# A hybrid decoder block on eight cores: x normalised amid the first projections, the units of the state-space groups interleaved, and the rows of cumulative sums fetched one chunk earlier

## The diff under test

The head is dissolved into the first attention step. SP loads first the identity (128 of the 1,280 constant columns) and the norm weight as four rows, then x in the order of blocks 8 to 15, 0 to 7 into four buffers; positions and the other constants come after the fourth block. PE spreads the norm weight over the partitions with four matmuls (`pick`), DVE keeps it (`nw_b`) and scales x by 1/rms and weight in one operation; ACT moves the transposed block out of PSUM. The angles are computed on 128 partitions by 256 positions in nine short operations after the fourth block, ACT takes three sines, stores them in DRAM and reads them back in the shape of the tables from its own queue. `first_step` writes the order: blocks 0 to 7 with the gate path's unit `za(0,0)` amid them, then units `za(0,1)`, `za(1,0)`, `za(1,1)`, q, q, k, k, each with one or two blocks of x, then four more k/v pieces. The gate units of head blocks 0 and 1 leave the steps g = 1. POOL's second and third weight tile wait for x blocks 5 and 7.

In the state-space groups the units come as B, B, C, x, x, gate, x, x, x, x, z, x, z, x, z, z; `csb_dma` is issued for chunk q + 2 at `f1(q)`; POOL issues tile i + 3 at the unit after the last use of tile i.

```diff
 def sp_program(SP, m, ev):
+    SP.dma_start(out=m.cst[:, 0:128], in_=m.cst_d[:, 0:128])
+    SP.dma_start(out=m.nw_row[0:4, :], in_=m.nw_d[:, :])
+    for n in range(NB):
+        if n >= 4:
+            SP.wait_ge(*ev.at("x scaled", n - 4))
+        SP.dma_start(out=m.xin[n % 4], in_=m.x[XORD[n] * 128:(XORD[n] + 1) * 128, :])
...
             csb_dma(0, 0)
+            csb_dma(0, 1)
         elif it[0] == "f1":
             _, g, c = it
-            nx = g * 8 + c + 1
+            nx = g * 8 + c + 2
...
 def act_program(A, m, ev):
+        elif kind == "xe":
+            A.wait_ge(*ev.at("xT", n))
+            A.activation(out=m.xnT[:, :, t0:t0 + 128], in_=bank(4 + 2 * (n % 2), 2)..., func=AF.Copy)
+            if n == 3:
+                A.wait_ge(*ev.at("angle"))
+                for j, row, sign in ((0, 0, 1.0), (1, 1, -1.0), (2, 1, 1.0)):
+                    ins = A.activation(out=m.turns[:, j, :], in_=m.tf[:, row, :], func=AF.Sin, ...)
...
 def dve_program(V, m, ev):
-        V.tensor_scalar(out=m.xsb[tb % 2], in0=m.xin[tb % 2], scalar1=rs, scalar2=None, op0=ALU.mult)
-        V.tensor_tensor(out=m.xnT[:, :, tb * 128:(tb + 1) * 128], in0=bank(...), in1=nwT..., op=ALU.mult)
-        table_step(tb)
+            V.scalar_tensor_tensor(out=m.xsb[n % 3], in0=m.xin[n % 4], scalar=rs, in1=m.nw_b, op0=ALU.mult, op1=ALU.mult)
+            if n == 3:
+                angles()
...
 def ssd_plan():
-            units = [("conv", g, 4, 0), ("conv", g, 4, 1)] + [("conv", g, i, h) for i in range(4) for h in range(2)]
-            units += [("conv", g, 5, 1), ("gate", 8 + g)] + [("z", g, wt, q) for q in range(2) for wt in range(2)]
+            units = [("conv", g, 4, 0), ("conv", g, 4, 1), ("conv", g, 5, 1), x[0], x[1], ("gate", 8 + g), x[2], x[3], x[4], x[5], z[0], x[6], z[1], x[7], z[2], z[3]]
```

More of the change, by code:

```diff
@@ L278, in attn_plan @@
         first.append(len(slots))
-        slots += [[u] for u in attn_units(*st)]
+        if st != (0, 2):
+            slots += [[u] for u in attn_units(*st)]
     first.append(len(slots))
@@ L290, in attn_plan @@
                 slots[b + 4].append(("s5", hb, g, i))
-    out = []
+    out = first_step()
     for sl in slots:
@@ L367, in ssd_plan @@
             if g < 8:
-                if 2 <= s <= 11:
+                if s >= 2 and units[s - 2][0] == "conv" and units[s - 2][2] != 5:
                     out.append(("tr",) + units[s - 2][1:])
-                if s in (5, 7, 9, 11):
-                    out.append(("hist", g, (s - 5) // 2))
+                if s >= 3 and units[s - 3] in x[::2]:
+                    out.append(("hist", g, units[s - 3][2]))
                 if g == 0 and s in (1, 2):
@@ L382, in ssd_plan @@
                 out.append(("f1", g, 0))
-            if g < 8 and 1 <= s <= 11:
+            if g < 8 and s >= 1 and units[s - 1][0] == "conv":
                 out.append(("silu",) + units[s - 1][1:])
@@ L931, in act_program @@
     bank, cst = m.bank, m.cst
-    A.wait_ge(*ev.at("cst"))
-    for tb in range(NB):
-        A.wait_ge(*ev.at("xin", tb))
-        if tb >= 2:
-            A.wait_ge(*ev.at("xT", tb - 2))
-        A.activation(out=m.xsb[tb % 2], in_=m.xin[tb % 2], func=AF.Square, accum_out=m.stat[:, tb:tb + 1]).then_inc(*ev.sig("x_squared", "x squared", tb))
-        rs = m.stat[:, 16 + tb:17 + tb]
-        A.wait_ge(*ev.at("x mean", tb))
-        A.activation(out=rs, in_=rs, func=AF.Sqrt).then_inc(*ev.sig("x_root", "x root", tb))
@@ L1214, in dve_program @@
[L1214 to L1218 removed]
+    V.wait_ge(*ev.at("ident"))
+    V.tensor_copy(out=m.pick[0:4, :, :], in_=cst[0:4, 0:4].unsqueeze(2).to_broadcast([4, 4, 128])).then_inc(*ev.sig("row_pickers", "pick"))
+    V.tensor_copy(out=m.cbf[:, 0:128], in_=cst[:, 0:128])
@@ L1510, in pool_program @@
     for i in range(WI["dt",] + 3):
+        if i in (1, 2):
+            P.wait_ge(*ev.at("xin", 2 * i + 3))
         w_dma(i)
+    used = {WLASTUSE[i]: i for i in WLASTUSE}
+    free = WI["dt",]
     for it in PLAN:
-        if it in FIRST:
-            w_dma(FIRST[it] + 2)
+        if it[0] in ("conv", "gate", "z"):
+            if free is not None:
+                w_dma(free + 3)
+            free = used.get(("halo mm", it[1]) if it[0] == "conv" and it[2] == 5 else ("proj",) + it)
         if it[0] == "f1":
```

239 lines of the change are left out of this document (151 added, 88 removed).

## What the kernel has to compute

```python
xn = rms_norm(x, norm_w)                     # (2048 tokens, 2048)
q, k, v, z_attn, z_ssd, xbc, dt_raw, gate_logits = split(xn @ w_in)
q, k = partial_rope(q, pos), partial_rope(k, pos)
attn = dilated_mixture_attention(q, k, v)    # 3 groups of heads, merged by softmax weights
y_attn = (attn * silu(z_attn)) @ w_attn_br
ssd = ssd_mixer(xbc, z_ssd, dt_raw, ...)     # conv, chunked scan of 128 tokens, 8 groups
y_ssd = ssd @ w_ssd_br
gates = sigmoid(gate_logits + gate_b)
merged = gates[0] * y_attn + gates[1] * y_ssd
out = rms_norm(x + merged @ w_out, final_norm_w)
```

## Baseline

| | |
|---|---|
| median of 3 runs (lowest to highest) | 2864.47 us (2864.35 to 2875.57) |
| profiled execution | 2863.66 us |
| its span on the slowest core (core 5) | 2862.6 us |
| spans of the eight cores | 2828.6 to 2862.6 us |
| PE busy | 2499.0 us (87%) |
| DVE busy | 1635.8 us (57%) |
| ACT busy | 1257.0 us (44%) |
| POOL busy | 325.1 us (11%) |
| mean granted clock of TensorE, core 5 | 0.964 |

### One profiled run, no edit

One profiled execution on the slowest core, in us unless ns is written; L12 is line 12 of the kernel. 1 busy time (PEld: TensorE's weight loads), 2 busy tenths in 40 slices (PEclk: granted clock), 3 DMA queues, 4 the chain that ended last, 5 costly groups with the idle time before them and its releaser, 6 DMA issues.

```text
span 2862.6 us, 45957 instructions; the slowest of 8 cores (2828.6 to 2862.6 us)
## 1 busy us (share of the span) xinstructions
PE 2499.0 (87%) x16226; PEld 1469.5 (51%) x16226; DVE 1635.8 (57%) x2208; ACT 1257.0 (44%) x2515; POOL 325.1 (11%) x317
## 2 busy tenths in 40 slices
PE   1299988988988998999899888989898969999998
PEld 1266665664655564464546464645454534444443
DVE  4646557558466654539596867777786825211133
ACT  2213433333333345448576767666675735200012
POOL 0000000000000001001111111111111112233310
PEclk9999999999999999999999999999999989999999
DMA  6312432343341348242535243434343479867674
GB/s 178 122 30 54 84 64 49 73 70 63 68 81 45 65 65 136 35 84 54 100 60 90 59 87 73 80 73 78 82 78 74 86 160 138 162 119 133 119 164 144
DMA packets 206207, 255.87 MB, mean 89 GB/s; under 512 B 120544, under 2 KB 164064, under 8 KB 191456
## 3 DMA queue, kind: packets, MB, share of 16 engines
q0 software_dynamic: 131472, 130.30, 31.7%
q1 hardware_dynamic: 74512, 122.64, 14.2%
HBM read 348.19 MB, written 35.00 MB: 134 GB/s over the span
## 4 chain that ended last, share of the span: by engine, by line
PE 57%; DVE 19%; DMA 10%; issue 10%; ACT 3%; DVEq 1%; SPq 1%; POOL 0%; ACTq 0%; POOLq 0%
PE ps L618 20%; PE ps L653 10%; PE ps L667 9%; PE ps L781 8%; DVE arena L1377 6%; PE ps L902 3%; DMA arena<-CSd 3%; PE ps L678 2%; DMA Gd<-arena 1%; DMA xnT<-w_o 1%; DMA Std<-arena 1%; DVE arena L1351 1%; DMA arena<-Std 1%; DVE arena L1244 1%; PE ps L634 1%
## 5 line engine op out<-in xcount | busy, mean ns | idle before, releaser
L618 PE MATMUL ps<-xnT,wbf 128*128 128x512 bf16 x4352 | 993.0, 388 | 12.1 <-DVE arena L1328 9.2
L618 PEld LDWEIGHTS ps<-xnT,wbf 128*128 128x128 bf16 x4352 | 428.3, 100 | 532.5 <-issue 64.1
L653 PE MATMUL ps<-xnT,wbf 128*128 128x512 bf16 (+1 forms) x2048 | 440.0, 374 | 27.8 <-DVE arena L1244 24.8
L1377 DVE SCALAR_TENSOR_TENSOR arena<-arena,cst_s 128x1024 f32<-128x1024 f32 x264 | 344.2, 1304 | 38.0 <-ACT arena L1057 19.3
L653 PEld LDWEIGHTS ps<-xnT,wbf 128*128 128x128 bf16 x2048 | 193.7, 99 | 252.8 <-issue 41.7
L667 PE MATMUL ps<-wbf,xnT 128*128 128x256 bf16 x2368 | 277.7, 280 | 22.5 <-DVE arena L1244 22.4
L667 PEld LDWEIGHTS ps<-wbf,xnT 128*128 128x128 bf16 x2368 | 256.7, 124 | 38.0 <-issue 24.0
L1501 POOL DMA_DIRECT2D wbf<-wt x145 | 111.9, 772 | 1429.6 <-PE ps L653 646.7
L781 PE MATMUL ps<-wbf,xnT 128*128 128x256 bf16 x2048 | 229.8, 274 | 0.1
L781 PEld LDWEIGHTS ps<-wbf,xnT 128*128 128x128 bf16 x2048 | 199.7, 98 | 25.9 <-issue 1.8
L1258 DVE TENSOR_TENSOR arena<-ps,arena 128x512 f32<-128x512 f32 (+1 forms) x96 | 65.9, 687 | 257.4 <-PE ps L710 257.2
(11 more groups left out here) (163 smaller groups left out, 3076.1 us busy)
## 6 DMA issues: line engine op xcount, KB each, us to landing
wbf<-wt POOLq DMA_DIRECT2D x88, 1024.0 KB, 8.9
arena<-CSd SPq DMA_DIRECT2D x64, 512.0 KB, 4.6
wbf<-wt POOLq DMA_DIRECT2D x56, 512.0 KB, 7.5
arena<-x SPq DMA_DIRECT2D x24, 1024.0 KB, 5.9
Od<-arena SPq DMA_DIRECT2D x64, 128.0 KB, 2.4
arena<-Od SPq DMA_DIRECT2D x32, 256.0 KB, 2.8
Gd<-arena SPq DMA_DIRECT2D x32, 256.0 KB, 4.6
arena<-Gd SPq DMA_DIRECT2D x32, 256.0 KB, 7.7
```

The lines of the kernel that those rows point to most:

```text
L618: ins = PE.matmul(out=bank(b0 + tt), lhsT=wb[:, kc, ct * 128:(ct + 1) * 128], rhs=rhs(koff + kc, tt), start=(first and kc == 0), stop=(las ...
L653: ins = PE.matmul(out=bank(b0 + j + n)[:, 0:t1 - t0], lhsT=wb[:, kc, ct * 128:(ct + 1) * 128], rhs=m.xnT[:, kc, t0:t1], start=(kc == 0), s ...
L1377: V.scalar_tensor_tensor(out=m.cacc[k % 2], in0=m.xraw[h][:, t:t + 1024], scalar=cst[:, C_CW + cti * 4 + t:C_CW + cti * 4 + t + 1], in1=m. ...
```

## Timing with the edit

Run time went down by 5.3%.

The changed kernel takes 2718.14 us (median of four runs, 2706.54 to 2723.5) where the kernel before, on the same chip, takes 2869.35: a ratio of 0.947, 95% interval 0.943 to 0.951. The forecast was 2694 within 2655 to 2735. The profiled execution spans 2717.5 us, 145.1 less than before.

What follows compares the result with a forecast made beforehand. PE was taken to lose time waiting in the head, on late DVE in the state-space groups, and in the ninth run. Head and attention 77.9, groups 80.2 and ninth run 12 sum to 170.1; 2863.66 less that is 2693.6 us, range 2655 to 2735.

Steps and rivals of the forecast that it cites:

- rival (1): State-space groups: VectorE still paces them, so only the late rows go, 24 us less, 2718 in all; chance 0.13.
- three signs of being wrong: Groups staying near 140 us, the head's mixed part over 90 us, or a granted clock below 0.95 in the groups.
- Head, 51.1 predicted: Head: blocks mixed with the first step's units end that step at 178.5 us instead of 229.6, gaining 51.1.
- Attention, 26.8 predicted: Attention: `za` units leave two steps, each 79.31 us with them and 65.93 without, twice 13.4, gaining 26.8 us.
- Groups, 80.2 predicted: State-space groups: 136 us each, six gaining 12.8 us and the first 3.4, from earlier rows and interleaved units.
- part of the 29.0: Groups: PE's 29.0 us of waits for the cast state, partly from POOL's tile loads holding back the cast.
- the 9.4 per group: Groups: the loss to late rows of cumulative sums in each of the six groups after the first, 9.4 us.
- Ninth run, 12 predicted: Ninth run: the 8.40 us wait goes, 13.6 of the 14.71 stays, 2.6 returns from slow clock, gaining 12.
- Rival (2): Head: ACT and DVE pace it throughout, the first step ends at 200 us, 2715 in all; chance 0.12.
- (3): Groups: they come down to PE's own 129 us, 2645 in all; chance 0.06.
- (4): Groups: rows come no earlier, as SP waits for a later `MT`; only interleaving gains, 2750 in all; chance 0.04.
- (5): Groups and ninth run: TensorE is granted a lower clock; 0.80 adds 252 us, 2946 in all; chance 0.03.

## Afterwards

### Why the prediction came out as it did

The time fell 24 us above the forecast, inside the range. It is the time that rival (1) gave, 2718, but not by its mechanism: the groups came to 136.3 us ((1063.8 - 109.8)/7), not 139.4, and VectorE's wait for the rows is gone. Of the shortfall, 26.4 us on the mean of the cores, 24.8 come from three terms: head, ninth run and tail. None of the prediction's three signs of being wrong came (136.3 a group, 88.4 us for the mixed part of the head, a granted clock of 0.99 in a group).

**Head, 51.1 predicted, 40.4 measured: the largest miss.** The step that failed is "the first step ends at 178.5. Before, it ended at 229.6". The two numbers are not the same mark. 229.6 is the first score, and a unit of the next step, 7.0 us, stands between the first step's end and that score in both programs (183.53 and 190.53 in the rows above). Like with like, the forecast was 185.5 against 229.6, 44.1. The rest, 3.7 on the mean and 5.0 on core 3, is lateness. There block 3 came out of PSUM at 36.7 instead of 35 and block 7 at 67.1 instead of 64.6, and the mixed part up to the first v unit took 88.4 us instead of the 85.8 that the working implies: PE waits 14.2 us in it, where the sum had 11. The slow units behind waits were sized about right: two pairs take 16.34 and 16.13 us instead of 14.2, 4.1 for the 3.5 in the sum. x0's landing at 14.04 for 11.5 does not settle it alone: with x0 at 8.81 the fourth block came late instead, and the first unit gained 0.6. The table loads, nine in the sum at 11.5, measure 8.3 for eight. By the Trainium skill (ScalarE: Activation LUTs, "Table sets: the hidden batching unit"), at about 2.7 us a switch, eight would be worth about 22 us, an estimate; the run that takes them out does not agree, at 8.3.

**Attention, 26.8 predicted, 27.3 measured.** The mechanism held: a step without `za` is 64.2 us, where one with it was 79.31. That the figures meet so closely is luck. On the two profiled slowest cores it would have been 31, since the stage varies by 24 us from core to core, which the prediction did not see; and the runs that keep the old head put the stage's mean at 919.4 and 921.0 instead of 926.3, so a gain of 20 to 22 is as well supported.

**Groups, 80.2 predicted, 78.3 measured, with the parts wrong.** The prediction gave 56 to the rows, 24 to the interleaving, and tile loads only as "part of the 29.0". The runs give 46.9 to the rows (51.5 when taken out last), 19.0 to the interleaving, 13.5 to the tile loads. The mis-sized step is the 9.4 per group: it set the later groups against the first, 139.4, as if nothing but the rows parted them; with early rows and everything else as before a group is 140.8. The two short terms and the unpriced one cancel to within 2 us by luck, so the right sum confirms the period of 136, not the split into parts.

**Ninth run, 12 predicted, 2.2 measured.** The step that failed is "I leave 13.6 of it, and give back 2.6 of slow clock". The 8.40 went, as said. But what had waited 14.71 was not left with 13.6: PE now reaches the weight tile sooner and waits 14.03 for it and 4.86 for a gate's readout, some 20 us in all. Nor did the 2.6 come back: the two units behind these waits lose 3.6 us against 7.07 each. The rows' lateness had hidden other consumers of the same burst. The prediction named ACT's gate units behind the 7 MB, not the weight tiles. With the 7 MB in pieces the stage falls by 13.2.

**Tail, 0 predicted, -4.3 measured.** 3.4 of it is the longer wait for the output weights, a transfer that no part of the change touches. The step that failed put the tail at nothing; why the wait grew stays open.

Rival (2) had part of its way: it ended the first step at 200, the forecast at 178.5, and the step ended at 183.5 on core 3, a quarter of the way. Rivals (3) and (4) did not occur, nor did (5): the granted clock is 0.99 in a group and 1.00 in the dense stretch.

### What to carry to other kernels

Compare a stage before and after at the same instruction, and check what stands between a stage's end and the mark that you read. When one wait behind a burst of transfers is taken away, list everything else that the burst delays; whoever is next in line inherits the wait, and here dividing the burst paid 13.2 us, and moving the rows ahead of it 3.6 to 4.8. A stage that varies from core to core may be a wait on memory with no slack: here one more slot between the store and its use took 28 us from the slowest core.

### What the runs showed of the hardware

The statistics move in pieces of 16 bytes (four floats of a row) out of and into SBUF, but for the widest dilation's stores, which go in pieces of 256. In the rows above 8 KB of the former land after 11.0 and 8.1 us on the two cores, 16 KB of the latter after 3.8 and 4.5. By the Trainium skill (DMA: Bandwidth & Descriptors, "Specifications") full rate wants transfers of at least 512 bytes; no piece of the statistics reaches that. The stores agree as far as they go, the smaller pieces taking longer for half the bytes; the loads in 16-byte pieces do not, 16 KB in 3.4 us on core 7. Why two cores differ by 3 to 5 us in the same transfers no run here explains.

A switch of ScalarE's tables shows as one load of 1.28 us with the next activation right behind it:

```profile
77.01 1.28 ACT L1056 ACT_TABLE_LOAD   x1 [9.90 <-PE ps L746]
78.31 1.02 ACT L1056 ACTIVATE arena<-ps 128x1024 bf16<-128x1024 f32 x1
```

PE ran 241.79 us without a gap at a granted clock of 1.00, while 0.91 is the mean of the head's first 155.56 us, where it kept waiting for blocks.
